# A two-layer hybrid decoder step: operands at both edges of the state space stage made tile by tile, the last group's norm moved into its loop, and four buffers for the rows of running sums

### What does this kernel compute?

```python
# layer 0 ends, layer 1 follows
h = h + swiglu(rmsnorm(h, norm_ffn[0]), ...)
hn = rmsnorm(h, norm_mix[1])
z, xbc, dt = split(hn @ w_in)                 # 8 groups of 4 heads
xs, B, C = split(silu(causal_conv4(xbc)))
acs = cumsum(dt * A)                          # within a chunk of tokens
y = (C B^T * exp(acs_i - acs_j) * dt) xs + exp(acs) * (C state) + d * xs
v = rmsnorm_per_group(y * silu(z)) * norm_g
h = h + v @ w_out
h = h + swiglu(rmsnorm(h, norm_ffn[1]), ...)  # then the final norm
```

### What does the change do?

At both entries, as soon as VectorE has added a tile (8 tiles by 3 thirds) into h, ScalarE writes its high part with the gain as scale and its square, and VectorE writes its low part; the work buffer with h times gain and GpSimd's part in it go away. The squares lie in the work buffers, one for each third. The last group's norm of the first third and part of the second run inside its chunk loop, its product with w_out starts there, and the barrier is gone; the mean of the squares takes two products instead of an addition on GpSimd and one product. Rows of running sums have four buffers (one of them in two halves), and the next group's rows for its chunks 1 and 2 are loaded in the group before. The core of the diff:

```diff
-        decay_rows = [rows_a[:, 0:HG * L], carve(HG * L, m0), carve(HG * L)]
+        rows_c, rows_d = carve(HG * L, m0), carve(HG * L)
...
+        decay_rows = [[rows_a[:, 0:HG * L]], [rows_b0, rows_b1], [rows_c], [rows_d]]
...
-        def phase_end(eng, n):
-
-            eng.drain().then_inc(phase_done, 1)
-            eng.wait_ge(phase_done, 4 * n)
...
+        def edge_tile(q):
+
+            return q // 8, q % 8, slice(q // 8 * TC, (q // 8 + 1) * TC)
+
+        def edge_bank(q):
+
+            return (0, 1, 2, 5, 3, 4)[q % 6]
+
+        def out_tile(g, k):
+
+            return (k // 12, k % 4, k // 4 % 3) if g == NG - 1 else (k // 12, k // 3 % 4, k % 3)
...
-                            pe.wait_ge(res_added, RA_SSD + 24 * NG - 6 + 3 * v + c + 1)
+                            q = max(q for q in range(24) if edge_bank(q) == 3 * v + c)
+                            pe.wait_ge(res_added, RA_SSD + 24 * (NG - 1) + q + 1)
                         dense(3 * v + c, v, FULL, xhi, xlo, c)
-                    if c:
+                    if n == N_FFN1:
+                        norm_sums(n, [c])
+                    elif c:
                         norm_sums(n, [0] if c == 1 else [1, 2])
...
-                        if c:
-                            norm_sums(N_SSD, [0] if c == 1 else [1, 2])
+                        norm_sums(N_SSD, [c])
...
+                    if last and c == 6:
+                        vsum_last(0)
+                    if last and c == NCH:
+                        vsum_last(1)
+                        out_last(0)
                     s3(c)
 
+                if last:
+                    out_last(1)
+                    out_last(2)
                 pe.wait_ge(st_ready, CH * g + CH)
                 for j in range(2):
                     mm = turn(m_bank[:, j * P:(j + 1) * P], st[:, j * P:(j + 1) * P])
                 mm.then_inc(so_turned, 1)
 
+            def out_last(q):
+
+                c, k, cs = edge_tile(q)
+                j, m = k // 4, k % 4
+                if k == 0:
+                    pe.wait_ge(v_lo, 3 * (NG - 1) + c + 1)
+                if q == 4 * j:
+                    unit_ready(U_FFN1 - 2 + j)
+                if q < 3:
+                    pe.wait_ge(res_added, RA_SSD + 24 * (NG - 1) - 3 + q + 1)
+                elif q == 4:
+                    pe.wait_ge(v_root, 3 * (NG - 1) + 2)
+                elif q == 5:
+                    pe.wait_ge(yg_ready, CH * NG)
+                elif q >= 6:
+                    pe.wait_ge(res_added, RA_SSD + 24 * (NG - 1) + q - 5)
+                dense(edge_bank(q), j, [m * P, 512 + m * P], ahi, alo, c)
+
+            def vsum_last(c):
+
+                pe.wait_ge(v_sq, 3 * (NG - 1) + c + 1)
+                pe.wait_ge(v_root, 3 * (NG - 1) + c)
+                if c == 2:
+                    pe.wait_ge(so_kept, NG)
+                src = vsq if c else vsq_last
+                for j in range(2):
+                    mm = pe.matmul((m_bank if c == 2 else bc_bank)[:, 0:TC], mean_w[:], src[:, j, :], start=j == 0, stop=j == 1)
+                mm.then_inc(v_sum, 1)
...
-            phase_end(pe, 1)
-            vsum(NG - 1, 0)
-            for q in range(24):
-                j, m, c = q // 4 % 2, q % 4, q // 8
-                if q % 8 == 0:
-                    pe.wait_ge(v_lo, 3 * (NG - 1) + c + 1)
-                    if c + 1 < NC:
-                        vsum(NG - 1, c + 1)
-                if q == 4 * j:
-                    unit_ready(U_FFN1 - 2 + j)
-                if q >= 6:
-                    pe.wait_ge(res_added, RA_SSD + 24 * (NG - 1) + q - 5)
-                dense(q % 6, j, [m * P, 512 + m * P], ahi, alo, c)
+            group(NG - 1, False, last=True)
+            for q in range(3, 24):
+                if q == 8:
+                    vsum_last(2)
+                out_last(q)
...
+            def edge(added, base, gain, u, done, between=()):
+
+                for q in range(24):
+                    c, k, cs = edge_tile(q)
+                    act.wait_ge(added, base + q + 1)
+                    act.activation(xhi[:, k, cs], h[:, k, cs], ACT.Copy, scale=params[:, gain + k:gain + k + 1]).then_inc(b_hi, 1)
+                    if q == 23:
+                        split(u + 1, 1, done)
+                    sq = act.activation(work_f[c][:, k, :], h[:, k, cs], ACT.Square)
+                    if k == 7:
+                        sq.then_inc(h_sq, 1)
+                    if q == 20:
+                        split(u, 0, done - 4)
+                    for at, f in between:
+                        if q == at:
+                            f()
...
+                    edge(res_added, RA_SSD + 24 * (NG - 1), C_FFN + KT, u0, A_FFN1,
+                         ((7, lambda: vnorm_b(NG - 1, 2)), (10, lambda: vnorm_c(NG - 1, 2))))
+                    root(n, 0)
+                    root(n, 1)
+                    split(u0 + 2, 0, A_FFN1 + 5)
+                    root(n, 2)
+                    split(u0 + 3, 1, A_FFN1 + 6)
...
-            late_norm(N_SSD, lambda c: 24 + 8 * (c + 1), U_SSD, A_SSD)
+            edge(f_down, 24 * (FP - 1), C_MIX + KT, U_SSD, A_SSD)
+            for c in range(NC):
+                root(N_SSD, c)
...
+                act.wait_ge(v_ready, CH * g + (4, 7, CH)[c] if g == NG - 1 else CH * g + CH)
+                if g == NG - 1 and c == 0:
+                    act.wait_ge(st_out, 32 * NG)
+                elif g == NG - 1 and c == 2:
+                    act.wait_ge(v_sum, 3 * g + 2)
+                act.activation(vsq_last if g == NG - 1 and c == 0 else vsq, chunk(zb, c), ACT.Square).then_inc(v_sq, 1)
...
+                    load_rows(0, 2)
...
+                    if last and c == 6:
+                        vnorm_a(g, 0)
+                if last:
+                    vnorm_a(g, 1)
+                    vnorm_c(g, 0)
                 far_states(g, NCH)
                 if not first:
                     split(u + 9, 1, xa + 42)
+                if last:
+                    vnorm_b(g, 1)
...
+                if g == NG - 1 and c == NCH:
+                    vnorm_b(g, 0)
...
-                    load_rows(g, 2)
                     load_rows(g, 3)
+                    load_rows(g, 4)
                 if c > 1:
                     far_states(g, c - 1)
                 if c:
                     act.wait_ge(e_done, n + 1)
-                if 0 < c <= 6:
-                    load_rows(g, c + 3)
-                elif c == 7 and g + 1 < NG:
+                if 0 < c <= 5:
+                    load_rows(g, c + 4)
+                elif c == 6 and g + 1 < NG:
+                    load_rows(g + 1, 2)
+                elif c == 9 and g + 1 < NG:
                     load_rows(g + 1, 1)
 
             def far_states(g, c):
@@ -1543,17 +1629,18 @@
 
             def load_rows(g, c):
 
-                src = acs_rows[c - 1:c, HG * g:HG * g + HG, :].rearrange("a h l -> a (h l)").broadcast_to([L, HG * L])
-                act.dma_start(decay_rows[(c - 1) % 3][0:L], src).then_inc(rows_in[(c - 1) % 3], 16)
+                tiles = decay_rows[(c - 1) % 4]
+                n = HG // len(tiles)
+                for a, tile in enumerate(tiles):
+                    src = acs_rows[c - 1:c, HG * g + n * a:HG * g + n * a + n, :].rearrange("a h l -> a (h l)").broadcast_to([L, n * L])
+                    act.dma_start(tile[0:L], src).then_inc(rows_in[(c - 1) % 4], 16)
...
-            phase_end(act, 1)
-            vnorm_a(NG - 1, 0)
-            for c in range(NC):
-                vnorm_b(NG - 1, c)
-                vnorm_c(NG - 1, c)
+            group(NG - 1, False, last=True)
+            vnorm_c(NG - 1, 1)
+            vnorm_a(NG - 1, 2)
...
+                sq = sqb if n == N_FFN0 else work_f[c]
                 dve.wait_ge(h_sq, x + 1)
-                dve.tensor_tensor(sqb[:, 0:4, :], sqb[:, 0:4, :], sqb[:, 4:8, :], ALU.add).then_inc(h_fold, 1)
+                dve.tensor_tensor(sq[:, 0:4, :], sq[:, 0:4, :], sq[:, 4:8, :], ALU.add).then_inc(h_fold, 1)
                 dve.wait_ge(h_fold, 2 * x + 1)
-                dve.tensor_tensor(sqb[:, 0:2, :], sqb[:, 0:2, :], sqb[:, 2:4, :], ALU.add).then_inc(h_fold, 1)
+                dve.tensor_tensor(sq[:, 0:2, :], sq[:, 0:2, :], sq[:, 2:4, :], ALU.add).then_inc(h_fold, 1)
                 dve.wait_ge(h_fold, 2 * x + 2)
-                dve.tensor_tensor(acc[c], sqb[:, 0, :], sqb[:, 1, :], ALU.add).then_inc(h_acc, 1)
+                dve.tensor_tensor(acc[c], sq[:, 0, :], sq[:, 1, :], ALU.add).then_inc(h_acc, 1)
+
+            def edge_low(q, base, gain):
+
+                c, k, cs = edge_tile(q)
+                dve.wait_ge(b_hi, base + q + 1)
+                x = dve.scalar_tensor_tensor(xlo[:, k, cs], h[:, k, cs], params[:, gain + k:gain + k + 1],
+                                             xhi[:, k, cs].bitcast(F32), ALU.mult, ALU.subtract)
+                if k == 7:
+                    x.then_inc(n_lo, 1)
...
```

(147 more changed lines are left out.)

70 lines of the change are left out of this document (33 added, 37 removed).

### What did one profiled run look like?

The page is one execution under the profiler, slowest core; times in us unless marked ns, Lnnn a source line. Parts: engine busy times, 40 slices in busy tenths (PEclk is TensorE's granted clock), DMA queues, the critical chain, the costliest instruction groups (busy, mean ns, idle before and its releaser), DMA issues.

```text
span 3240.2 us, 48660 instructions
## 1 busy us (share of the span) xinstructions
PE 3146.8 (97%) x18714; PEld 3013.4 (93%) x18714; DVE 1464.0 (45%) x2566; ACT 959.0 (30%) x1839; POOL 1085.2 (33%) x936
## 2 busy tenths in 40 slices
PE   7999999999999998999999999999979999999999
PEld 6995899999999997898999999999969999999998
DVE  3006363322333228675665757657574322222233
ACT  4225331111111112354443444435432111111112
POOL 5113352222232224344242443424444222222231
PEclk8999999999999999999999999999989999999999
DMA  4110011111111110212222121221201111111111
GB/s 125 39 39 18 27 47 46 39 45 45 40 44 45 45 39 27 66 51 71 63 64 71 49 71 55 65 71 54 68 28 46 46 45 39 45 45 40 45 45 68
DMA packets 233784, 163.80 MB, mean 51 GB/s; under 512 B 7322, under 2 KB 215442, under 8 KB 233616
## 3 DMA queue, kind: packets, MB, share of 16 engines
q1 hardware_dynamic: 224536, 146.42, 15.4%
q10 hardware_dynamic: 9120, 15.66, 1.4%
HBM read 147.20 MB, written 15.58 MB: 50 GB/s over the span
## 4 chain that ended last, share of the span: by engine, by line
PE 65%; issue 19%; POOL 7%; DVE 5%; ACT 2%; DMA 1%; POOLq 0%; DVEq 0%; SPq 0%; ACTq 0%
PE bank L614 53%; POOL wlo L2105 3%; PE bank L605 3%; POOL arena L2198 2%; PE bank L1041 1%; DMA arena<-acs_rows 1%; PE bank L1078 1%; PE bank L1084 1%; PE bank L1046 1%; PE bank L1047 1%; DVE arena L1665 1%; PE bank L902 1%; PE bank L756 1%; PE bank L766 1%; PE bank L767 1%
## 5 line engine op out<-in xcount | busy, mean ns | idle before, releaser
L614 PE MATMUL bank<-xhi,whi 128*128 128x368 f32 x3840 | 1285.3, 335 | 18.5 <-POOL xlo L2114 6.1
L614 PE MATMUL bank<-xlo,whi 128*128 128x368 f32 x3840 | 1273.2, 332 | 0.0
L614 PE MATMUL bank<-xhi,wlo 128*128 128x368 f32 x3840 | 1270.1, 331 | 0.0
L2105 POOL TENSOR_TENSOR wlo<-stage,whi 128x1024 fp32r<-128x1024 f32 x192 | 466.0, 2427 | 1428.1 <-ACT whi L1194 1428.1
L614 PEld LDWEIGHTS bank<-xhi,whi 128*128 128x128 f32 x3840 | 726.3, 189 | 31.8 <-issue 17.9
L614 PEld LDWEIGHTS bank<-xlo,whi 128*128 128x128 f32 x3840 | 725.0, 189 | 3.3
L614 PEld LDWEIGHTS bank<-xhi,wlo 128*128 128x128 f32 x3840 | 725.3, 189 | 0.0
L614 PE MATMUL bank<-ahi,whi 128*128 128x368 f32 x1392 | 481.2, 346 | 8.0 <-DVE h L1954 5.7
L614 PE MATMUL bank<-alo,whi 128*128 128x368 f32 x1392 | 463.7, 333 | 0.0
L614 PE MATMUL bank<-ahi,wlo 128*128 128x368 f32 x1392 | 462.9, 333 | 0.0
L1194 ACT ACTIVATE whi<-stage 128x1024 fp32r<-128x1024 f32 x220 | 231.0, 1050 | 596.8 <-PE bank L614 592.3
(11 more groups left out here) (225 smaller groups left out, 2989.6 us busy)
## 6 DMA issues: line engine op xcount, KB each, us to landing
stage<-in_ssd_w_in SPq DMA_DIRECT2D x48, 512.0 KB, 4.1
stage<-in_ffn_w_gate SPq DMA_DIRECT2D x44, 512.0 KB, 3.8
stage<-in_ffn_w_up SPq DMA_DIRECT2D x44, 512.0 KB, 3.8
stage<-in_ffn_w_down SPq DMA_DIRECT2D x44, 512.0 KB, 3.7
stage<-in_cf_w_pw SPq DMA_DIRECT2D x24, 512.0 KB, 4.1
arena<-acs_rows ACTq DMA_DIRECT2D x48, 210.2 KB
arena<-in_state_ssm SPq DMA_DIRECT2D x16, 512.0 KB, 5.1
out_ss_s<-arena SPq DMA_DIRECT2D x16, 512.0 KB, 3.6
```

Of the source, the lines that this page charges most:

```text
L614: mm = pe.matmul(bank[b][:, 0:TC], w[:, slot, w0:w0 + P], x[:, k, cs], start=n == 0, stop=n == 3 * len(offs) - 1)
L2105: pool.tensor_tensor(wlo[:, slot, :], stage[:, slot, :], whi[:, slot, :].bitcast(F32), ALU.subtract)\
```

### How long did it take before?

| what | value |
|---|---|
| median of 3 runs | 3239.56 us (3238.5 to 3241.37) |
| the profiled execution's own time | 3241.95 us |
| its span in the profile | 3240.2 us |
| mean granted TensorE clock | 0.989 |
| TensorE busy | 3146.8 us, 97% |
| VectorE busy | 1464.0 us, 45% |
| GpSimd busy | 1085.2 us, 33% |
| ScalarE busy | 959.0 us, 30% |

### Did it help?

Change in run time: -1.2%.

The changed kernel takes 3200.2 us (median of 4 runs, 3197.57 to 3202.7) against 3239.03 us of the kernel before (3236.05 to 3241.37): a ratio of 0.9878, 95% interval 0.9862 to 0.9894, 39 us faster. The profiled execution took 3202.7 us, with a span of 3200.9 us.

What follows compares the result with a forecast made beforehand. TensorE was taken to bound the kernel nearly everywhere, waiting for VectorE and GpSimd at the state space stage's two edges. Front edge 13, groups 11 and back edge 19 us sum to 43 us: forecast 3197 us, range 3183 to 3214.

Steps and rivals of the forecast that it cites:

- a sum of 43 us: Whole change: 13 us at the front edge, 11 us inside the groups and 19 us at the back edge.
- the four buffers: Inside the groups: a fourth buffer brings back most of TensorE's 15.0 us of waits in 11 places, with clock drops: 11 us.
- the front edge: Entry to the state space stage: 10.1 us idle, a few more around it, folds leave VectorE's chain: 13 us.
- the back edge: Products' end at 2411.3 to next stage at 2448.4: 16.9 plus 6.7 us idle, about 10 at low clock: 19 us.
- What was given back: Back edge: norm's reciprocals between chunks and tiles on VectorE, mean in two products; some given back, included in the 19 us.
- the 3250 us named as the way to end slower: Last group's chunks wait for norm's root and reciprocals, tiles hold TensorE at low clock through both edges; slower 0.05.
- the 1.05 of the estimate: Both edges: about two operations a tile each on ScalarE and VectorE, estimated 1.05 us a tile, close to TensorE's pace.

### Why was the prediction right?

The forecast was 3197 us from a sum of 43 us; 3200.2 us was measured, and the traces part by 42.0 us over the stretches that the change touches. The direction and the sum were right, and the terms were off by 3 to 7 us each, in both directions; that they cancel to within 1 us is luck. Of the 39 us between the medians, the four buffers alone brought 15.5, and undoing the front edge (the entry to the state space stage) alone costs 9.5; most of the rest is the back edge (the last group's norm and output product and the entry to the second feed-forward block).

**The buffers are the largest part of the gain.** The prediction gave them 11 us, from TensorE's waits of 15.0 us for the weights made from the row tiles. Put into the old kernel alone they brought 15.5 us (3223.4 us); in the trace 14.9 us in the stretch of the groups and 2.9 us in the last group. The term was too small because it took only a part of the waits, and counted little for what stands behind a wait: of the groups in the kernel before, the first takes 3.7 us longer than in the changed kernel, the one in which the granted clock fell 3.2, and the other five 1.6 to 2.0 each. What matters is that chunk 2's rows lie there when the group comes to it. With the four buffers kept and only that load moved back into its own group the kernel took 3237.8 us, as long as before, and TensorE's waits for those weights were back, at 25.5 us.

**The front edge** was put at 13 us and brought 10.3 in the trace; putting it back alone cost 9.5 us (3209.7 us). The mechanism was only half right. The prediction named the work buffer, GpSimd's low parts and the folds (the additions that sum the squares) as a row of work, and credited the order by tiles: operands ready shortly after the last tile, and the folds off VectorE's chain. But with the order by thirds put back (high parts and squares made for a whole third at once) and GpSimd's low parts left out, so that nobody makes them, the stretch from the first feed-forward block to the first group is 825.4 us, against 824.5 in the changed kernel and 834.9 by thirds with them. And with the order by tiles kept and GpSimd given as much work that nobody uses, it is 831.0. So what pays is that GpSimd no longer works beside VectorE, whose gains (the copies of h times gain) took 0.88 us in the mean beside GpSimd's low parts and 0.51 without them; against a kernel that makes no low parts at all, the order by tiles with its low parts on VectorE is 1 us shorter there, 3.4 with the clock behind the edge. What the order by tiles is worth in itself stays open: a kernel by thirds with the low parts on VectorE was not run. Leaving the low parts out shows the sum of two effects, the slowing of VectorE and their own lateness, at 9.4 of the 10.4 us; the run with unused work shows the slowing, and the lower clock that follows from it, at 6.5. Nor did the folds leave the chain: one stands there still, with additions of 1.61, 3.01 and 0.55 us where 4.77, 4.00 and 3.62 stood.

**The back edge** was put at 19 us, from 16.9 and 6.7 us of idleness and a low clock, and brought 16.3, of which 2.9 are the buffers'. (The idleness is that of the whole stretch from 2362 to 2448, not only of the part from 2411.3 on that the prediction names.) The rest, 13.4 us, does not divide into a norm and an operand part: with the norm and barrier put behind the loop again the edge is 4.3 us longer, with the operands by thirds again 2.9 us. The norm acts ahead of the end of the last output product (4.2 us), the thirds behind it (5.0, with 2.1 given back ahead of it). The other 6.2 us are in neither run and lie ahead of that end. In the kernel before with the buffers alone TensorE waits there for GpSimd's addition of the squares, which neither run put back, and 5.4 us for VectorE's additions into h, partly beside gains that take 2.98 and 2.93 us instead of 0.41 while GpSimd works. That these waits are the 6.2 us is argued and not shown; a kernel with both halves undone was not run. GpSimd has its part behind that end too: by thirds with its low parts left out and made by nobody, this edge is 130.7 us, against 135.3 with them and 132.4 in the changed kernel.

**What was given back**, as the prediction said, stands in the loop of the last group: TensorE waits 3.5 us there for a chunk's y behind the norm's root and reciprocal. Behind the loop it still waits 3.6 us for the low part of the last third's norm. It stayed far from the 3250 us named as the way to end slower. ScalarE's two operations a tile took about 1.0 us (0.60 and 0.40 on the chain), and VectorE's 1.06 (0.46 and 0.60), near the 1.05 of the estimate.

### What carries over to other kernels?

Look at what a helper engine does to its neighbour before restructuring: leaving out 23 us of GpSimd's elementwise work gave nearly all that the finer order was thought to give at the front edge. (It has to be done somewhere: the changed kernel does it on VectorE.) When a pipeline has a wait of 1.6 us in every round, look for the one transfer that the round itself requests, and request it a round earlier, which may need one more buffer. Parts of a change must be undone one by one and together; subtraction gave 9 us for a part that was worth 2.9. And the old kernel is not the changed one with two parts undone: it also has what neither of them covers.

### What did the runs show of the hardware?

VectorE's additions with both operands in on-chip memory outside the accumulation banks, and its scaled copies (0.41 us without GpSimd), were held up by GpSimd's instructions, and additions that read an accumulation bank were not. In the kernel before, at the front edge, in order of time (start, length):

```profile
1256.93 2.08 DVE L1665 TENSOR_SCALAR arena<-h,params 128x368 f32<-128x368 f32 x1
1258.93 0.53 DVE L1748 TENSOR_TENSOR h<-h,bank 128x368 f32<-128x368 f32 x1
1259.49 2.95 DVE L1665 TENSOR_SCALAR arena<-h,params 128x368 f32<-128x368 f32 x1
1262.37 4.84 DVE L1690 TENSOR_TENSOR arena<-arena 128x1472 f32<-128x1472 f32 x1
1267.24 3.98 DVE L1692 TENSOR_TENSOR arena<-arena 128x736 f32<-128x736 f32 x1
1271.26 3.61 DVE L1694 TENSOR_TENSOR arena<-arena 128x368 f32<-128x368 f32 x1
```

A fold is additions of 1.67, 0.93 and 0.54 us when GpSimd is idle, as a later one in the same trace; here they take 4.84, 3.98 and 3.61, each about 3.1 us more than alone, while one instruction of GpSimd's low parts took 3.5 us in the median. So each addition seems to have waited for most of one whole instruction of GpSimd. The addition into h between the scaled copies takes its 0.53. This agrees with the Trainium skill, "SBUF — State Buffer", section "Who interferes with whom": a pair of ports is shared by the two engines as an exclusive lock, and a VectorE instruction with two inputs in that memory contends with a GpSimd instruction that reads it, as a scaled copy in a two-port mode does, while one with at most one such input outside these modes does not. Which mode the scaled copies ran in, no row here shows.

A wait can cost a second time through the clock behind it, and its length alone did not tell when. With the rows of chunk 2 late, TensorE was busy for 2.44 of 6 us, and the granted clock of the next 8 us was 0.79. In that kernel the six groups behind the first have one wait of 2.6 to 3.6 us each; TensorE's busy time grew by 1.8 to 2.0 us in five of them, and by 0.2 us, at a clock of 1.00, in the one with a wait of 3.0 us. In the kernel before, with waits of 1.5 to 1.9 us, it fell in one of the six: behind a wait of 1.5 us (0.66 over the next 5 us), while behind the one of 1.9 us it stayed at 1.00.
